# Layer 0's second norm: two of four token tiles turned and normed inside the first feed-forward product

**Trace summary.** How to read it: one execution, slowest core, us unless ns; L and a number is a source line. 1 busy time by engine, 2 the same in 40 slices (tenths; PEclk the granted TensorE clock), 3 DMA queues, 4 the chain that set the end, 5 groups by cost and what they waited for, 6 DMA issues and landing times.

```text
span 1931.4 us, 30701 instructions
## 1 busy us (share of the span) xinstructions
PE 1870.8 (97%) x11823; PEld 1564.7 (81%) x11823; DVE 1143.9 (59%) x1754; ACT 929.3 (48%) x1417; POOL 195.4 (10%) x191
## 2 busy tenths in 40 slices
PE   6999999999999999999999999999999999999998
PEld 3875556888878888888875699999989878899996
DVE  4326567333355555523536666677745578799887
ACT  3237556322234333311436655455534656487783
POOL 4000001000011322210100000023301000100000
PEclk8999999999999999999999999999999999999999
DMA  8435672433332232333355057645557442544443
GB/s 300 127 112 175 201 250 71 100 94 97 93 106 88 87 108 87 109 99 98 109 169 164 1 127 191 188 137 190 187 178 227 142 143 88 174 148 141 150 134 109
DMA packets 235460, 265.32 MB, mean 137 GB/s; under 512 B 6598, under 2 KB 175920, under 8 KB 235360
## 3 DMA queue, kind: packets, MB, share of 16 engines
q1 hardware_dynamic: 230464, 249.32, 41.6%
q0 software_dynamic: 4448, 13.49, 2.2%
q10 hardware_dynamic: 448, 1.12, 0.2%
HBM read 262.81 MB, written 1.10 MB: 137 GB/s over the span
## 4 chain that ended last, share of the span: by engine, by line
PE 87%; DVE 8%; ACT 3%; issue 1%; DMA 1%; SPq 0%; DVEq 0%; ACTq 0%
PE bank L492 23%; PE bank L493 23%; PE bank L494 23%; PE bank L748 3%; PE bank L769 2%; PE bank L756 2%; PE bank L486 2%; PE bank L539 2%; PE bank L603 2%; DVE weights_fine L1954 1%; PE bank L1030 1%; DMA region<-in_w_mod 1%; ACT weights_coarse L1217 1%; PE bank L571 1%; PE bank L995 1%
## 5 line engine op out<-in xcount | busy, mean ns | idle before, releaser
L1954 DVE TENSOR_TENSOR weights_fine<-region,weights_coarse 128x2048 fp32r<-128x2048 f32 (+2 forms) x181 | 417.7, 2308 | 341.4 <-ACT weights_coarse L1217 340.5
L1217 ACT CAST weights_coarse<-region 128x2048 fp32r<-128x2048 f32 (+3 forms) x185 | 355.1, 1919 | 342.1 <-PE bank L494 321.1
L492 PE MATMUL bank<-normed_coarse,weights_coarse 128*128 128x256 f32 (+1 forms) x1104 | 368.7, 334 | 1.5 <-DVE normed_fine L2108 0.8
L493 PE MATMUL bank<-normed_fine,weights_coarse 128*128 128x256 f32 (+1 forms) x1104 | 368.4, 334 | 0.0
L494 PE MATMUL bank<-normed_coarse,weights_fine 128*128 128x256 f32 (+1 forms) x1104 | 368.4, 334 | 0.0
L492 PEld LDWEIGHTS bank<-normed_coarse,weights_coarse 128*128 128x128 f32 x1104 | 209.7, 190 | 22.5 <-issue 1.9
L494 PEld LDWEIGHTS bank<-normed_coarse,weights_fine 128*128 128x128 f32 x1104 | 209.7, 190 | 20.6
L493 PEld LDWEIGHTS bank<-normed_fine,weights_coarse 128*128 128x128 f32 x1104 | 209.7, 190 | 20.3
L492 PE MATMUL bank<-x_turned_coarse,weights_coarse 128*128 128x256 f32 x616 | 177.9, 289 | 5.6 <-DVE weights_fine L1954 4.2
L494 PE MATMUL bank<-x_turned_coarse,weights_fine 128*128 128x256 f32 x616 | 175.7, 285 | 0.0
L493 PE MATMUL bank<-x_turned_fine,weights_coarse 128*128 128x256 f32 x616 | 175.6, 285 | 0.0
(11 more groups left out here) (303 smaller groups left out, 3475.0 us busy)
## 6 DMA issues: line engine op xcount, KB each, us to landing
region<-in_w_mod SPq DMA_DIRECT2D x48, 1024.0 KB, 5.4
region<-in_w_up SPq DMA_DIRECT2D x44, 1024.0 KB, 5.1
region<-in_w_in_c SPq DMA_DIRECT2D x30, 1024.0 KB, 5.2
region<-in_w_in_ab SPq DMA_DIRECT2D x20, 1024.0 KB, 5.3
region<-in_w_in SPq DMA_DIRECT2D x32, 512.0 KB, 4.9
region<-in_w_down SPq DMA_DIRECT2D x16, 1024.0 KB, 5.0
region<-in_w_in SPq DMA_DIRECT2D x14, 1024.0 KB, 5.2
region<-in_w_in SPq DMA_DIRECT2D x16, 384.0 KB, 3.5
```

The costliest lines, as they stand in the source:

```text
L492: nc.tensor.matmul(o, sc, mc, start=first, stop=False)
L493: nc.tensor.matmul(o, sc, mf, start=False, stop=False)
L1217: nc.scalar.copy(w_co[:, p, 0:size], raw_w[:, s, 0:size]).then_inc(coarse_ready, 1)
L1954: nc.vector.tensor_tensor(w_fi[:, p, 0:size], raw_w[:, s, 0:size], w_co[:, p, 0:size].bitcast(F32), ALU.subtract).then_inc(fine_ready, 1)
```

**Old kernel.**

| | before |
|---|---|
| time, median of 3 runs | 1933.93 us (1933.52 to 1935.86) |
| profiled execution | 1933.26 us |
| its span | 1931.4 us |
| mean granted TensorE clock | 0.994 |
| PE busy | 1870.8 us (97%) |
| DVE busy | 1143.9 us (59%) |
| ACT busy | 929.3 us (48%) |
| POOL busy | 195.4 us (10%) |

**Reference program.**

```python
def rms_norm(x, g):
    y = xf * lax.rsqrt(jnp.mean(xf * xf, axis=-1, keepdims=True) + EPS)
    return (y * g.astype(jnp.float32)).astype(x.dtype)

def modulate(x, g, shift, scale):
    return rms_norm(x, g) * (1 + scale) + shift

def conv_ffn(h, lp):
    u = h @ lp["w_up"]            # 1024 -> 2 * 2816
    ...                           # convolution over 3 tokens, silu(a) * v
    return (jax.nn.silu(a) * v) @ lp["w_down"]

x = x + gt2 * conv_ffn(modulate(x, lp["g_norm2"], sh2, sc2), lp)
xc = xc + c_gt2 * conv_ffn(modulate(xc, lp["g_norm2"], c_sh2, c_sc2), lp)
```

**Change tried.** Layer 0's second norm has four tiles, layer 1's has two. In layer 0, TensorE now turns only tiles 0 and 1 ahead of the product. Tiles 2 and 3 are turned by a new function, late_transposes, which stands in the product's first half after the first accumulator's 24 matmuls. They go to banks 4 to 7 and are counted by a semaphore of their own, late_turned. VectorE and ScalarE first finish tiles 0 and 1, and then do tiles 2 and 3 from those banks; the square sum of tile 3 on ScalarE moves behind tile 1. The 11 idle matmuls ahead of tile 3's transposes are gone in layer 0, and those ahead of the product are 20 instead of 9.

```diff
--- before.py
+++ after.py
@@ -392,6 +392,7 @@
         conv_mid, silu_done, m_done = sem("conv_mid"), sem("silu_done"), sem("m_done")
         bias_loaded, up_cleared, up_loaded = sem("bias_loaded"), sem("up_cleared"), sem("up_loaded")
         tri_loaded, ln_loaded, ln_root = sem("tri_loaded"), sem("ln_loaded"), sem("ln_root")
+        late_turned = sem("late_turned")
         abs_ready, lng_ready, gate_ready = sem("abs_ready"), sem("lng_ready"), sem("gate_ready")
         d_ready, exps_ready = sem("d_ready"), sem("exps_ready")
         qe_ready, kd_ready, qd_ready = sem("qe_ready"), sem("kd_ready"), sem("qd_ready")
@@ -611,9 +612,9 @@
 
             def norm(nt, project=False, started=0):
 
-                for t in range(nt):
+                for t in range(nt if project else 2):
                     if t == nt - 1 and not project:
-                        keep_busy(11 if nt == 4 else 4)
+                        keep_busy(4)
                     if t >= started:
                         xn_transposes(t)
                     if project and t == 1:
@@ -851,6 +852,16 @@
                 for c in range(0, D, WIDE):
                     wide_product(yT, [(t, WIDE) for t in range(items_of(l))], 1 if c else 3, None if c else y_ready)
 
+            def late_transposes():
+
+                for t in (2, 3):
+                    seen_next(xn_ready)
+                    for half in range(2):
+                        for k in range(4):
+                            mm = nc.tensor.transpose(pb[2 * t + half][:, k * P:(k + 1) * P],
+                                                     xn[:, t % 2, (4 * half + k) * P:(4 * half + k + 1) * P], ident[:, :])
+                        mm.then_inc(late_turned, 1)
+
             def ffn_up(l):
                 n = items_of(l) * P
 
@@ -866,6 +877,8 @@
                             for s in range(n // SEQ):
                                 second_normed()
                                 for j in range(2):
+                                    if (s, j) == (0, 1):
+                                        late_transposes()
                                     for k in range(KD):
                                         at = slice(s * SEQ, (s + 1) * SEQ)
                                         mm = three(accs[j][:, at], [v[:, k, j * P:(j + 1) * P] for v in w],
@@ -944,7 +957,7 @@
                 if l:
                     keep_busy(10)
                 norm(items_of(l))
-                keep_busy(18 if l else 9)
+                keep_busy(18 if l else 20)
                 ffn_up(l)
                 ffn_down(l)
 
@@ -1279,25 +1292,32 @@
                         act.wait_ge(h_ready, before + t - 1)
                     elif t >= 2:
                         seen_next((h_even, h_ready)[t % 2])
-                    b, ps = take()
+                    late = second and t >= 2
+                    if late:
+                        act.wait_ge(late_turned, 2 * t - 3)
+                        ps = pb[2 * t]
+                    else:
+                        b, ps = take()
                     for k in range(4):
                         m = nc.scalar.activation(affine[:, t % 2, k, :], ps[:, k * P:(k + 1) * P], ACT.Identity,
                                                  scale=mod_gain[:, l, second, k, t // 2:t // 2 + 1],
                                                  bias=mod_t[:, l, 3 * KD * second + k, t // 2:t // 2 + 1])
-                        if k < 3:
+                        if k < 3 or late:
                             step(m)
-                    read(m, b)
-                    act.wait_ge(bank_read[b], u.reads_now(b))
+                    if not late:
+                        read(m, b)
+                        act.wait_ge(bank_read[b], u.reads_now(b))
                     settle()
                     nc.scalar.copy(hT[0][:, 0:4, t * P:(t + 1) * P], affine[:, t % 2, 0:4, :]).then_inc(h_coarse, 1)
-                    if updates and t == 0 and nt > 3:
+                    if updates and t == int(second) and nt > 3:
                         row_root(3, updates - nt)
                     if l == second == 0 and t < 2:
                         act.wait_ge(ctx_loaded, 16)
                         squares_of_x([t + 2])
                         settle()
                         roots_of_x(t + 2, t + 3)
-                    skip()
+                    if not late:
+                        skip()
                     if t == l == second == 0:
                         skip(2)
                     if not second:
@@ -2047,17 +2067,20 @@
                 used = []
                 if second:
                     units = []
-                    for t in range(nt):
+                    for t in range(2):
                         skip()
                         units.append(later())
-                    for t in range(nt):
-                        new = t + nt // 2
-                        if new < nt:
-                            if new >= 2:
-                                dve.wait_ge(gemm_done, units[new - 2][1])
-                            norm_begin(new, new + 1)
-                            xn_of(new)
+                    if nt == 2:
+                        norm_begin(1, 2)
+                        xn_of(1)
+                    for t in range(2):
                         norm_out(l, t, second, used, units[t])
+                    for t in range(2, nt):
+                        dve.wait_ge(gemm_done, units[t - 2][1])
+                        norm_begin(t, t + 1)
+                        xn_of(t)
+                    for t in range(2, nt):
+                        norm_out(l, t, second, used, (None, 2 * t - 2, None))
                     seen[h_even].next()
                     return
                 for t in range(nt):
@@ -2077,9 +2100,14 @@
                 if unit is None:
                     skip()
                     unit = later()
-                b, ps = made(unit)
                 reads = unit[2]
-                used.append(unit[1])
+                late = reads is None
+                if late:
+                    dve.wait_ge(late_turned, unit[1])
+                    ps = pb[2 * t + 1]
+                else:
+                    b, ps = made(unit)
+                    used.append(unit[1])
                 if second and t >= 2 and t % 2 == 0:
                     seen_next(h_even)
                 if t >= 1 and not second:
@@ -2088,10 +2116,11 @@
                     m = nc.vector.tensor_scalar(affine[:, t % 2, k, :], ps[:, (k - 4) * P:(k - 3) * P],
                                                 mod_gain[:, l, second, k, t // 2:t // 2 + 1],
                                                 mod_t[:, l, 3 * KD * second + k, t // 2:t // 2 + 1], ALU.mult, ALU.add)
-                    if k < 7:
+                    if k < 7 or late:
                         step(m)
-                read(m, b)
-                dve.wait_ge(bank_read[b], reads)
+                if not late:
+                    read(m, b)
+                    dve.wait_ge(bank_read[b], reads)
                 settle()
                 at = slice(t * P, (t + 1) * P)
                 if second and t % 2 == 0:
```

**Estimate beforehand.** TensorE was taken as bound by the norm, whose inputs come from a VectorE chain; a 4.1 us earlier product start, spent again on transposes and a wait, summed to +0.3 to +0.4 us: 1934.2 us, between 1931.8 and 1937.0 us.

**Effect.** The edit hardly moved the run time (+0.13%).

The kernel after took 1937.42 us in the median of 20 runs (1934.57 to 1937.88), the kernel before 1933.99 us (1933.01 to 1937.1, 20 runs). The ratio is 1.0013, with a 95% interval of 1.0007 to 1.0018: 2.5 us more, between 1.4 and 3.5 us. The difference of the medians, 3.4 us, lies at the upper end of that.

What follows compares the result with a forecast made beforehand.

Steps and rivals of the forecast that it cites:

- The earlier start: Layer 0's second norm: with tiles 2 and 3 put off, the feed-forward product starts at about 576.8 us, 4.1 us earlier.
- The gain spent again: Feed-forward product: 1.9 us of transposes inside it and a 2.5 us wait for the second pair; sum +0.3 to +0.4 us.
- The clock: Feed-forward product: new gaps of 1.5 and 2.5 us lower TensorE's clock, 11.6 us takes twice as long, about 1943 us; slower 0.08.
- within 0.2%: Whole kernel: time stays within 0.2% of before, chance 0.87, against faster 0.05 and slower 0.08.

**Why the prediction was nearly right, and what it left out.**

The main cause of the measured loss: the change starts the feed-forward product 4.2 us earlier and loses all of it again, because TensorE then does 1.9 us of transposes inside the product and waits 2.6 us for tiles 2 and 3, and that wait brings its clock down to 1.2 GHz for 3.4 us. The stretch of norm and product, from the first transposes to ScalarE's third read of the product's results, takes 31.28 us instead of 29.42 us. Of these 1.86 us, 1.47 us are the clock, since with the wait filled by idle matmuls it takes 29.81 us; the other 0.39 us are the order of the work. The rest of the 3.6 us between the two profiled executions lies outside the stretch: 0.39 us ahead of it, by chance, and 1.4 us behind it, where the clock is at the lower level for 10.2 instead of 6.8 us.

**The earlier start** was forecast at 4.1 us, from VectorE's chain of 6.2 us for a pair of tiles. Measured from the first transposes the product starts at 7.97 us instead of 12.17 us, 4.2 us earlier. The chain was of that length both times (570.79 to 576.96 us and 581.12 to 587.30 us). This step was right. The prediction did not say what had held the start before, and it was not the idle matmuls alone: ten more of them, 2.24 us, lengthened the stretch by only 1.24 us.

**The gain spent again** was forecast as a wait of 2.5 us ahead of the product's second half and a sum of +0.3 to +0.4 us. The wait is 2.61 us. The second pair can't be normed before tile 2 is turned, and its transposes stood behind 24 matmuls of the product; VectorE was idle 2.45 us meanwhile. With the same transposes behind 12 matmuls its chain and the second half began 1.4 us earlier, and the stretch took 28.39 us, 1.03 us less than before the change. With the clock held, the order as changed costs 0.39 us: this step was right as well, in its mechanism and in its size.

**The clock** is the term that was left out of the sum. The prediction had it only as an unlikely way to a slower kernel, and took the lower level for the whole 11.6 us product, 1943 us in all. (Twice as long would be 11.6 us on top of the forecast of 1934.2 us, 1945.8 us; the two numbers do not agree.) It fell in the product in both profiles of the changed kernel and in neither of the unchanged one, and for 3.4 us only, at a price of 1.47 us. That it is the 2.6 us wait that brings it down is shown by the same kernel with idle matmuls in that wait, where the clock stayed at 1.00, and by the one with the wait cut to 1.2 us. A likely fall with a small price belonged into the likeliest case. The Trainium skill, "TensorE: Matmul & The Clock Gate", section "Terms", puts the penalty at the throttled time times the share of pulses withheld. By that page the estimate is 3.4 x 0.5 = 1.7 us; the runs show 1.47 us.

**The total.** The forecast was 1934.2 us, within 0.2% of before. The ratio, 1.0013, puts the change at +2.5 us (1.4 to 3.5 us), still under 0.2%. The median of 1937.42 us lies just above the range of 1931.8 to 1937.0 us. That the answer "within 0.2%" held is in part luck: what the prediction had set against it, the fall of the clock, did happen, and was small enough to stay inside. The 1.86 us of this stretch lie within the interval of the ratio, but the medians differ by 3.4 us, both times. Both profiles of the changed kernel also have 1.4 and 1.8 us more behind the product than the first profile of the unchanged one. That is the clock again: it is at the lower level there for 10.2 us, in the unchanged kernel for 6.8 us in both profiles, and the added 3.4 us lie near 1500 us, where the same work took 16.41 instead of 14.86 us.

**What stays open** is why the clock falls there longer. Neither the new banks nor the fall at 589 us is needed for it: the unchanged kernel with a mere delay ahead of the product had 10.2 us as well, the same 6.8 us near 1500 us, and 2.3 us more behind the product; the changed kernel with both waits filled had 10.2 us, in other places, and 1.7 us more. With the second wait alone filled it was 3.4 us, with the transposes behind 12 matmuls 6.8 us, and the part behind took 0.1 and 0.0 us more. One profile of each does not tell whether the arrival time decides it. The unchanged kernel against itself gave a ratio of 0.9997 (0.9988 to 1.0006), so the comparison by itself brings in no more than some 1.2 us on the slower side. Open is also whether the 2.6 us wait would bring the clock down without the wait of 1.6 us ahead of it.

**What to carry to other kernels.**

When work is moved from ahead of a product into it, follow the second consumer as well: here the pair put off came 6.2 us after its own transposes, and the place of the transposes in the product, not the start of the product, set the end. Look where the chain's engine sits idle (2.45 us here) and move its input forward. Price a new wait on TensorE with the clock in it: a wait of 2.6 us behind one of 1.6 us cost another 1.5 us at the lower level, while waits of 1.6 us, and of 1.6 and 1.2 us, cost nothing in the clock here. When a change of 0.1% is judged, add up the time at the lower clock in the whole execution: 3.4 us more of it far behind the change were worth as much as the fall beside it.

**What the runs showed of the hardware.**

- The clock's fall came behind the wait, not in it: the second half ran at full rate, 0.12 us a matmul, from 587.44 to 588.9 us and only then at 0.21 us. Eleven idle matmuls (22 records, 2.62 us) in the wait held the clock at 1.00. The rows show it at 0.50 or at 1.00; a window between, such as 0.54, mixes the two, as the matmuls' spacing of 0.21 and 0.12 us in it shows. The Trainium skill, "TensorE: Matmul & The Clock Gate", section "What's actually happening", states the same two levels, and these traces agree.
- Two VectorE operations from SBUF to SBUF took up to four times as long beside one of GpSimd: the copy of 128x512 with two SBUF inputs took 1.77 to 1.79 us instead of 0.69 us, and ended about 0.55 us behind GpSimd's; the scaling of 128x1024 (xn) took 2.89 us before and 0.75 us after, where it no longer meets GpSimd. The four reads from PSUM took 1.36 us either way. The Trainium skill, "SBUF — State Buffer", section "Who interferes with whom", says that the second to start is blocked until the first has finished, for operations that copy or scale in a two-port mode and for those with two SBUF inputs, and that other operations are not touched. The durations agree in kind, that of the PSUM reads too; but the copy and the scaling ended 0.55 us behind GpSimd's recorded end, sooner than the 0.69 and 0.75 us that each takes alone, so that a block up to that end is not what the rows show (GpSimd's recorded ends are rough). Whether the scaling ran in a two-port mode no row shows.
